# Regrouping the prompt attention's TensorE order and the SyncE load order in a decoder-layer kernel

## The chip, the cores and the metric

One core of one Trainium2 chip runs the whole program. The metric is device time in microseconds (us) of one execution; before the change the median of 3 runs is 1399.51 us (1395.32 to 1402.18). The profile shown is of the execution that took 1395.32 us.

## The reference, cut to what matters

One layer of a decoder over 512 prompt tokens and 64 sample tokens (8 sequences of 8), width 1024, in float32:

```
h = rmsnorm(x);  z = h @ w_in                      # q, k, v, u, s, m, three gates
o_da = diff_attention(q, k, v)                     # 8 heads; samples also read 512 cached keys/values each
o_sg = gelu(u) * (causal_mix(rmsnorm(gelu(s))) + bias)
o_mx = cross_attention(m, mem_k, mem_v)            # 4 heads, 256 memory tokens; own memory per sample
merged = sum(sigmoid(gate_r) * (o_r @ w_branch_r)) # r = da, sg, mx
x = x + merged @ w_out
x = x + (silu(a) * b) @ w_down,  a, b = rmsnorm(x) @ w_up
y = rmsnorm(x)
```

In `_diff_attn_core` each head has two softmaxes, and their difference multiplies the values:

```
s = einsum('bqhcd,bkhcd->bchqk', q, k) * DA_DK ** -0.5 + bias
s = where(dist >= 0, s, NEG_INF);  p = softmax(s)
a = p[:, 0] - lam * p[:, 1];       o = rmsnorm(a @ v, subln_g) * (1 - lam_init)
```

## The kernel before, in words

All 576 tokens lie as columns, channels on partitions. A weight matrix is streamed as panels of 128x1024 (512 KB). Each panel is split into a high and a low float32r part: ScalarE writes `w_hi` (L694), VectorE writes `w_lo` (L1167), and TensorE runs 48 matmuls of 288 columns (8 steps k; high*high, high*low, low*high; two halves; L1869). Two slots (even and odd panels) hold `w_raw`, `w_hi`, `w_lo` and the accumulators. So the split of panel p+2 starts when panel p is done, and the load of a panel may start when the `w_lo` of the panel two earlier is done (`load_w`, L506).

Every engine's program is written out in order; semaphores tie them. Three stages matter here.

**Prompt attention under the panels of `da_gate`** (8 panels, one per head). A head has four query tiles with 128, 384, 256 and 512 keys, in that order (`TILE_ORDER`); 32 tiles in all. Per tile n: TensorE makes the two score blocks (`p_score`, L2024); VectorE adds the bias and takes the minimum (`p_logits`, L1382, two instructions); ScalarE takes the exponentials (`p_exps`, L842, two); VectorE combines the two (`p_combine`: L1392, L1394, L1400, into `a_p`); TensorE transposes `a_p` (`p_turn_probs`, L2034); ScalarE copies the result (`p_turned`, L851); TensorE multiplies by the values (`p_values`, L2043). `p_step(q)` is called after each of a panel's 8 steps k, with q = 8c + k, and says which of these stand there. On VectorE the order is fixed: `p_logits(n + 1)` stands in front of `p_combine(n)`. The tail of the attention runs behind the first two panels of the next stage. `p_turn_out` transposes a head's output (4 transposes, at every q divisible by 8).

**Sample attention under the 24 panels from `sg_branch` to `zm`.** Time is counted in units g of half a panel; `S_UNIT` gives the unit at which each of the 8 samples starts, and `sample_step(g)` puts its scores at unit S-1, its transposes at S+1, the values at S+2, and so on. Each sample reads 2 MB of keys (`key_pages`, two slots `k_even`, `k_odd`) and 2 MB of values (`value_pages`, one slot `v_pg`). SyncE (queue SP) issues these and the weight panels in an order sorted from the list `orders`; each entry then waits for its own slot. An entry that waits holds all that stand behind it.

**`da_proj` (8 panels), then the samples' memory attention.** VectorE evaluates panel n with gate n, read back from DRAM (`load_gate`, two slots `gate` and `scaled`); its instruction (L1510) frees the accumulator and the gate slot, and stands behind the `w_lo` of panel n+2 in VectorE's order. SyncE also loads here the memory keys and values of the first two samples (`km_pg`, `vm_pg`, 1 MB each) and the prompt's own (`kmT`, `vm_nat`, 1 MB each).

## Time and profile before

| what | value |
|---|---|
| runs | 1395.32, 1399.51, 1402.18 us |
| profiled execution, its time | 1395.32 us |
| its span | 1393.5 us |
| PE (TensorE) busy | 1319.4 us, 95% of the span |
| DVE (VectorE) busy | 667.9 us, 48% |
| ACT (ScalarE) busy | 524.2 us, 38% |
| mean granted TensorE clock | 0.984 |
| HBM | 129 GB/s over the span |
| chain that ended last | PE 61%, issue 30%, DVE 4%, DMA 2%, ACT 2% |

PE is the matmul engine, PEld its weight loads (they overlap). SPq is SyncE's queue of DMA issues. Matmuls are pipelined, so a matmul's duration is longer than the distance from its start to the next one's. The granted clock is given as a share of full speed; full speed is 2.4 GHz and the lower level is 1.2 GHz. "Issue" in the chain is time in which the engine waited for nothing that the profile shows.

### The profile page before, as it was taken

Reading aid. Unit: us, or ns where it says so; the run is one execution under the profiler, and the core shown is the slowest. Engines: PE = TensorE matmul, PEld = TensorE weight load, DVE = VectorE, ACT = ScalarE, POOL = GpSimd, SP = SyncE. Lnnn points to the kernel's source line nnn. Section 1 sums busy time; section 2 is a strip of 40 time slices with the busy share of each in tenths; the row PEclk is TensorE's granted clock in tenths of the full one; section 3 lists DMA queues with packets and bytes.
Section 4 is the critical chain, followed back from the end, with each engine's and each line's share of the span. In section 5 each row is a group of like instructions: output and inputs, shape, how many; then the busy total and the mean of one; then the engine's idle time right before and its main releaser. Section 6 shows DMA issues by size and latency. Waiting matters only on the chain.

```text
span 1393.5 us, 25871 instructions
## 1 busy us (share of the span) xinstructions
PE 1319.4 (95%) x9982; PEld 1237.4 (89%) x9982; DVE 667.9 (48%) x1172; ACT 524.2 (38%) x1009; POOL 52.1 (4%) x106
## 2 busy tenths in 40 slices
PE   5889999999899999999897899999899999999995
PEld 4789999999788888888895579999899999999995
DVE  5453232233466532222333333447888888863334
ACT  5342322222477722222312342235555555552221
POOL 1010000000001010000000000000000000000000
PEclk9999999999999999999999999999999999999998
DMA  5355221624122196867277602222122222212221
GB/s 201 122 173 189 85 83 63 203 98 145 67 72 86 59 307 208 276 197 244 78 239 288 256 29 78 77 89 91 69 103 100 90 90 90 91 61 91 91 90 68
DMA packets 82079, 178.96 MB, mean 128 GB/s; under 512 B 5870, under 2 KB 40942, under 8 KB 80983
## 3 DMA queue, kind: packets, MB, share of 16 engines
q1 hardware_dynamic: 80246, 170.90, 35.7%
q0 software_dynamic: 1760, 7.08, 1.5%
q8 instruction: 49, 0.80, 0.2%
q14 instruction: 24, 0.19, 0.0%
HBM read 166.13 MB, written 14.18 MB: 129 GB/s over the span
## 4 chain that ended last, share of the span: by engine, by line
PE 61%; issue 30%; DVE 4%; DMA 2%; ACT 2%; POOL 0%; SPq 0%; POOLq 0%; DVEq 0%; ACTq 0%
PE acc L1869 49%; PE ps L2024 2%; DMA vm_pg<-mem_v 2%; PE ps L2043 2%; PE ps L2097 1%; PE ps L2074 1%; DVE w_lo L1167 1%; PE acc L2239 1%; ACT w_hi L694 1%; PE ps L2034 1%; PE ps L1896 1%; PE ps L1989 1%; PE acc L2219 1%; DMA b_sel<-bias_select 1%; PE acc L2191 0%
## 5 line engine op out<-in xcount | busy, mean ns | idle before, releaser
L1167 DVE TENSOR_TENSOR w_lo<-w_raw,w_hi 128x1024 fp32r<-128x1024 f32 x144 | 176.7, 1228 | 411.3 <-ACT w_hi L694 410.4
L1869 PE MATMUL acc<-h_hi,w_hi 128*128 128x288 f32 x1152 | 258.8, 306 | 1.8 <-issue 0.8
L1869 PE MATMUL acc<-h_lo,w_hi 128*128 128x288 f32 x1152 | 247.8, 297 | 0.0
L1869 PE MATMUL acc<-h_hi,w_lo 128*128 128x288 f32 x1152 | 247.6, 296 | 0.0
L694 ACT ACTIVATE w_hi<-w_raw 128x1024 fp32r<-128x1024 f32 x144 | 151.6, 1054 | 186.5 <-PE acc L1869 107.4
L1869 PEld LDWEIGHTS acc<-h_hi,w_hi 128*128 128x128 f32 x1152 | 182.8, 189 | 9.5 <-issue 6.6
L1869 PEld LDWEIGHTS acc<-h_lo,w_hi 128*128 128x128 f32 x1152 | 185.1, 189 | 0.0
L1869 PEld LDWEIGHTS acc<-h_hi,w_lo 128*128 128x128 f32 x1152 | 185.0, 189 | 0.0
L2293 PE MATMUL acc<-xs_hi,w_hi 128*128 128x288 f32 x352 | 105.0, 298 | 5.3 <-DVE w_lo L1591 4.2
L2293 PE MATMUL acc<-xs_lo,w_hi 128*128 128x288 f32 x352 | 105.3, 299 | 0.0
L2293 PE MATMUL acc<-xs_hi,w_lo 128*128 128x288 f32 x352 | 105.3, 299 | 0.0
L2293 PE MATMUL acc<-xs_hi,w_lo_b 128*128 128x288 f32 x264 | 78.0, 296 | 0.0
L2293 PE MATMUL acc<-xs_lo,w_hi_b 128*128 128x288 f32 x264 | 77.8, 295 | 0.0
L2293 PE MATMUL acc<-xs_hi,w_hi_b 128*128 128x288 f32 x264 | 77.5, 294 | 0.0
L2320 PE MATMUL acc<-g_lo,w_hi 128*128 128x288 f32 x352 | 76.3, 298 | 0.0
L1869 PE MATMUL acc<-m_hi,w_hi 128*128 128x256 f32 (+1 forms) x256 | 66.6, 301 | 7.9 <-DVE w_lo L1167 3.3
L2293 PEld LDWEIGHTS acc<-xs_hi,w_hi 128*128 128x128 f32 x352 | 67.2, 191 | 5.8 <-DVE w_lo L1591 4.4
L2293 PEld LDWEIGHTS acc<-xs_lo,w_hi 128*128 128x128 f32 x352 | 67.1, 191 | 0.0
L2293 PEld LDWEIGHTS acc<-xs_hi,w_lo 128*128 128x128 f32 x352 | 67.1, 191 | 0.0
L2320 PE MATMUL acc<-g_hi_main,w_hi 128*128 128x288 f32 x304 | 65.6, 297 | 0.0
L2320 PE MATMUL acc<-g_hi_main,w_lo 128*128 128x288 f32 x304 | 65.4, 296 | 0.0
L1869 PE MATMUL acc<-m_lo,w_hi 128*128 128x256 f32 (+1 forms) x256 | 64.7, 294 | 0.0
(317 smaller groups left out, 2358.1 us busy)
## 6 DMA issues: line engine op xcount, KB each, us to landing
w_raw<-w_stream SPq DMA_DIRECT2D x166, 512.0 KB, 3.3
v_pg<-cache_v SPq DMA_DIRECT2D x32, 512.0 KB, 5.6
w_raw_b<-w_stream SPq DMA_DIRECT2D x22, 512.0 KB, 3.9
k_even<-cache_k SPq DMA_DIRECT2D x16, 512.0 KB, 6.2
k_odd<-cache_k SPq DMA_DIRECT2D x16, 512.0 KB, 6.8
km_pg<-mem_k SPq DMA_DIRECT2D x8, 1024.0 KB, 7.2
vm_pg<-mem_v SPq DMA_DIRECT2D x8, 1024.0 KB, 7.9
x_sb<-xT SPq DMA_DIRECT2D x8, 576.0 KB, 9.3
```

The costliest lines, as they stand in the source:

```text
L694: nc.scalar.activation(w_hi[:, u, :], w_raw[:, u, :], ACT.Copy).then_inc(w_hi_done, 1)
L1167: nc.vector.tensor_tensor(w_lo[:, u, :], w_raw[:, u, :], w_hi[:, u, :].bitcast(F32), ALU.subtract)\
L1869: last = nc.tensor.matmul(acc[a][:, c, 0:n], w[:, u, k * P:(k + 1) * P], x[:, k0 + k, c * n:(c + 1) * n], start=start and k == 0 and t == ...
L1896: last = nc.tensor.transpose(bank(4 + u)[:, j * P:(j + 1) * P], turn[:, u, j * P:(j + 1) * P], ident)
L1989: nc.tensor.matmul(bank(4 + u)[:, j * P:(j + 1) * P], s_nat[:, j, n * P:(n + 1) * P], sg_w[:, n, :], start=True, stop=True)
L2024: last = nc.tensor.matmul(bank(4 + c)[:, 0:w], qT[rows, h, i * P:(i + 1) * P], kT[rows, h, 0:w], start=True, stop=True)
L2034: last = nc.tensor.transpose(bank(6)[:, j * P:(j + 1) * P], a_p[:, m, j * P:(j + 1) * P], ident)
L2043: last = nc.tensor.matmul(bank(7)[:, i * DV:(i + 1) * DV], aT_p[:, m, j * P:(j + 1) * P], v_nat[:, j, h * DV:(h + 1) * DV], start=j == 0, ...
L2074: last = nc.tensor.matmul(bank(4 + c)[rows, 0:HK], q_blk[:, h, :], k_slot[e][:, h, c * HK:(c + 1) * HK], start=lane == 0, stop=lane == 1)
L2097: last = nc.tensor.matmul(bank(7)[rows, 0:256], pT_s[:, j * P + 32 * g:j * P + 32 * g + 32], v, start=j == 0, stop=j == PAGES)
L2293: last = nc.tensor.matmul(pair_bank(j, s), w[:, k * P:(k + 1) * P], x[:, k, X_KIND[j], :], start=BANK_START[j] and k == 0 and t == 0, stop ...
L2320: last = nc.tensor.matmul(acc[a][:, c, 0:HT], w[:, u, k * P:(k + 1) * P], x[:, c * HT:(c + 1) * HT], start=start and k == 0 and t == 0, st ...
```

## The change

The order in which `p_step` places the attention's pieces on TensorE changes, `S_UNIT` moves four samples by one unit, and SyncE's load order changes in two stages. No instruction of TensorE, VectorE, ScalarE or GpSimd is added or removed. In `p_step` a tile's pieces stood at even steps (score of a later tile, then the values of an earlier one) and odd steps (the transpose); now all stand at odd steps: transpose of tile n, values of tile n-1, score of tile n+2.

```diff
--- before.py
+++ after.py
@@ -86,7 +86,7 @@
 P_STEP = 2 * TILES_P + 1
 
 
-S_UNIT = (2, 7, 13, 18, 24, 29, 35, 40)
+S_UNIT = (2, 7, 13, 19, 24, 30, 36, 41)
 S_UNITS = 2 * 24
 
 
@@ -607,17 +607,16 @@
             sp.wait_ge(p_pv, TILES_P)
             sp.wait_ge(v_zero, 1)
             value_pages(0)
-            orders = [(2 * c - 2.5, "w", c) for c in range(2, 24)]
-            orders += [(S_UNIT[b] - 6 if b > 1 else 2.5, "k", b) for b in range(1, NB)]
+            sp.wait_ge(p_oss, HEADS)
+            key_pages(1)
+            orders = [(2 * c - 1, "w", c) for c in range(2, 24)]
+            orders += [(S_UNIT[b] - 6 if b > 2 else S_UNIT[0], "k", b) for b in range(2, NB)]
             orders += [(S_UNIT[b] - 3, "v", b) for b in range(1, NB)]
             for at_unit, kind, n in sorted(orders):
                 if kind == "w":
                     load_w(FIRST["sg_branch"] + 2 + n, n % 2)
                 elif kind == "k":
-                    if n == 1:
-                        sp.wait_ge(p_oss, HEADS)
-                    else:
-                        sp.wait_ge(s_scores, n - 1)
+                    sp.wait_ge(s_scores, n - 1)
                     key_pages(n)
                 else:
                     sp.wait_ge(s_pv, n)
@@ -638,23 +637,26 @@
                 sp.dma_start(vm_pg[:, e], mem_v[bass.ds(b, 1)].rearrange("a (m p) n -> (a p) m n", p=P))\
                     .then_inc(vm_loaded[e], 16)
 
-            for n in range(2):
-                load_w(FIRST["da_proj"] + 2 + n, n)
             sp.wait_ge(gate_stored, 16 * KT)
             sp.wait_ge(s_oout, NB)
             load_gate(0)
             load_gate(1)
-            for n in range(2, KT):
-                load_w(FIRST["da_proj"] + 2 + n, n % 2)
-                load_gate(n)
-                if n % 2 == 0 and n < 6:
-                    mem_keys(n // 2 - 1, n // 2 - 1)
-                elif n < 6:
-                    mem_values(n // 2 - 1, n // 2 - 1)
+            sp.wait_ge(o_lo_done, 2 * KT)
+            for e in range(2):
+                load_w(FIRST["da_proj"] + 2 + 2 * e, 0)
+                load_gate(2 + 2 * e)
+                load_w(FIRST["da_proj"] + 3 + 2 * e, 1)
+                load_gate(3 + 2 * e)
+                mem_keys(e, e)
+                mem_values(e, e)
+            load_w(FIRST["da_proj"] + 6, 0)
+            load_gate(6)
+            load_w(FIRST["da_proj"] + 7, 1)
+            load_gate(7)
             sp.wait_ge(early_stored, 48)
-            sp.wait_ge(o_lo_done, 2 * KT)
             sp.dma_start(kmT[:, :, :], mkT_out.rearrange("(k p) n -> p k n", p=P)).then_inc(kv_loaded, 16)
             sp.dma_start(vm_nat[:, :, :], mv_out.rearrange("(m p) n -> p m n", p=P)).then_inc(kv_loaded, 16)
+            stream(FIRST["da_proj"] + 8, FIRST["mx_branch"] + 2)
 
             mem_keys(2, 0)
             with sp.Fori(1, NB // 2 - 1) as i:
@@ -2047,12 +2049,14 @@
             def p_step(q):
 
                 n = (q - 3) // 2
-                if q % 2 == 0 and q // 2 + 1 < TILES_P:
-                    p_score(q // 2 + 1)
+                if q == 1:
+                    p_score(1)
                 if q % 2 and 0 <= n < TILES_P:
                     p_turn_probs(n)
-                if q % 2 == 0 and 4 <= q <= 2 * TILES_P + 2:
-                    p_values(q // 2 - 2)
+                if q % 2 and 0 < n <= TILES_P:
+                    p_values(n - 1)
+                if q % 2 and 0 <= n < TILES_P - 2:
+                    p_score(n + 2)
                 if q % 8 == 0 and 0 <= q // 8 - 2 < HEADS:
                     p_turn_out(q // 8 - 2)
```

The first place is TensorE in the second and third panel steps of the prompt attention. `ps<-kT,qT` is a score, `ps<-cst,a_p` a transpose, `ps<-v_nat,aT_p` a product with the values, and `acc<-h_..` the panel's matmuls. Before:

```order
1021 L2034 MATMUL ps<-cst,a_p 128x128 [waits p_a]
1022 L1869 MATMUL acc<-h_hi,w_hi 128x288 x2
1023 L1869 MATMUL acc<-h_lo,w_hi 128x288 x2
1024 L1869 MATMUL acc<-h_hi,w_lo 128x288 x2
1025 L2024 MATMUL ps<-kT,qT 128x512 [waits p_logit]
1026 L2024 MATMUL ps<-kT,qT 128x512
1027 L2043 MATMUL ps<-v_nat,aT_p 128x128 [waits p_aT]
1028 L1869 MATMUL acc<-h_hi,w_hi 128x288 x2
1029 L1869 MATMUL acc<-h_lo,w_hi 128x288 x2
1030 L1869 MATMUL acc<-h_hi,w_lo 128x288 x2
1031 L2034 MATMUL ps<-cst,a_p 128x128 [waits p_aT,p_a]
```

The same place of the changed program, from one transpose to the next:

```order
1028 L2036 MATMUL ps<-cst,a_p 128x128 [waits p_aT,p_a]
1029 L2036 MATMUL ps<-cst,a_p 128x128 x2
1030 L2045 MATMUL ps<-v_nat,aT_p 128x128 [waits p_aT]
1031 L2026 MATMUL ps<-kT,qT 128x512 [waits p_logit]
1032 L2026 MATMUL ps<-kT,qT 128x512
1033 L1871 MATMUL acc<-h_hi,w_hi 128x288 x2
1034 L1871 MATMUL acc<-h_lo,w_hi 128x288 x2
1035 L1871 MATMUL acc<-h_hi,w_lo 128x288 x2
1036 L1871 MATMUL acc<-h_hi,w_hi 128x288 x2
1037 L1871 MATMUL acc<-h_lo,w_hi 128x288 x2
1038 L1871 MATMUL acc<-h_hi,w_lo 128x288 x2
1039 L2036 MATMUL ps<-cst,a_p 128x128 [waits p_aT,p_a]
```

A score and the values of an earlier tile stood between two transposes with panel matmuls on both sides. Now the score stands right behind a transpose and the values, and only the twelve panel matmuls of two steps lie between it and the next transpose.

The second place is SyncE in `da_proj`. `w_raw` is a weight panel, `gate` and `scaled` are the two gate slots. Before:

```order
371 L629 DMA gate<-gate_d 128x576 [waits s_oout,gate_stored]
372 L629 DMA scaled<-gate_d 128x576
373 L506 DMA w_raw<-w_stream 128x1024 [waits w_lo_done]
374 L629 DMA gate<-gate_d 128x576 [waits acc_free0]
375 L633 DMA km_pg<-mem_k 128x2048
376 L506 DMA w_raw<-w_stream 128x1024 [waits w_lo_done]
377 L629 DMA scaled<-gate_d 128x576 [waits acc_free1]
378 L638 DMA vm_pg<-mem_v 128x2x1024
```

And now:

```order
369 L628 DMA gate<-gate_d 128x576 [waits s_oout,gate_stored]
370 L628 DMA scaled<-gate_d 128x576
371 L506 DMA w_raw<-w_stream 128x1024 [waits w_lo_done,o_lo_done]
372 L628 DMA gate<-gate_d 128x576 [waits acc_free0]
373 L506 DMA w_raw<-w_stream 128x1024 [waits w_lo_done]
374 L628 DMA scaled<-gate_d 128x576 [waits acc_free1]
375 L632 DMA km_pg<-mem_k 128x2048
376 L637 DMA vm_pg<-mem_v 128x2x1024
377 L506 DMA w_raw<-w_stream 128x1024 [waits w_lo_done]
```

The first weight row of each piece is another panel: before it is panel 4 of `da_proj` (2 and 3 stand ahead of the gates), now it is panel 2. Panel 4 is the last row of the second piece, behind gate 3 and both memory pages.

The third place is SyncE at the start of the sample attention, behind the first values (`v_new` ends them); the rows between the pieces read the page numbers. Before:

```order
124 L539 DMA v_new<-vs_out 8x1024
125 L506 DMA w_raw<-w_stream 128x1024 [waits w_lo_done]
126 L524 TENSOR_LOAD pages [waits p_oss]
...
141 L530 DMA k_odd<-cache_k 128x8x128
142 L506 DMA w_raw<-w_stream 128x1024 [waits w_lo_done]
143 L524 TENSOR_LOAD pages [waits s_pv]
```

And now:

```order
124 L539 DMA v_new<-vs_out 8x1024
125 L524 TENSOR_LOAD pages [waits p_oss]
...
140 L530 DMA k_odd<-cache_k 128x8x128
141 L524 TENSOR_LOAD pages [waits s_scores]
...
156 L530 DMA k_even<-cache_k 128x8x128
157 L506 DMA w_raw<-w_stream 128x1024 [waits w_lo_done]
158 L524 TENSOR_LOAD pages [waits s_pv]
```

The first weight panel there (panel 4 of the stage) stood ahead of the keys of sample 1; now it stands behind the keys of samples 1 and 2.

## Rows read from the trace of the kernel before

**Rows 1.** Windows: stretch, its length, busy time (instructions) by engine, PEclk, DMA share, GB/s.

```profile
366.00:484.00 118.00, 114.38 (x786) 93.48 (x787) 73.60 (x250) 81.71 (x248) 9.83 (x21) 0.99 0.18 63
484.00:686.00 202.00, 201.92 (x1798) 178.34 (x1797) 53.83 (x89) 49.08 (x98) 14.27 (x42) 1.00 0.69 225
686.00:749.00 63.00, 55.41 (x418) 53.97 (x422) 28.27 (x35) 15.56 (x21) 1.71 (x3) 0.97 0.62 213
690.00:694.00 4.00, 4.00 (x20) 4.00 (x20) 4.00 (x7) 2.13 (x4) 0.00 (x0) 0.57 0.73 268
54.00:66.00 12.00, 9.95 (x82) 9.71 (x83) 5.57 (x7) 4.71 (x9) 0.00 (x0) 1.00 0.26 87
```

**Rows 2.** Chain of work that ended last: start us, us, what.

```profile
148.94 51.21 PE acc L1869 x384
...
516.27 3.40 PE acc L1869 x24
...
689.62 52.96 PE acc L1869 x384
```

**Rows 3.** Groups of instructions on DVE, 366 to 484 us: busy us, mean ns; idle before.

```profile
L1400 DVE SCALAR_TENSOR_TENSOR a_p<-logit_p,small 128x128 f32<-128x128 f32 (+3 forms) x32 | 17.7, 552 | 0.9
L1382 DVE CUSTOM_DVE_ANT_0 logit_p<-ps,square 128x128 f32<-128x128 f32 (+3 forms) x32 | 14.4, 488 | 9.6 <-PE ps L2024 9.5
L1382 DVE CUSTOM_DVE_ANT_0 logit_p<-ps,rms_b 128x128 f32<-128x128 f32 (+3 forms) x32 | 14.4, 487 | 7.4 <-PE ps L2024 7.4
L1167 DVE TENSOR_TENSOR w_lo<-w_raw,w_hi 128x1024 fp32r<-128x1024 f32 x8 | 9.8, 1225 | 13.6 <-ACT w_hi L694 13.6
L1394 DVE TENSOR_SCALAR small<-small 128x1 f32<-128x1 f32 x32 | 8.7, 273 | 1.2
...
L1392 DVE RECIPROCAL small<-small 128x1 f32<-128x1 f32 x32 | 5.1, 161 | 11.5 <-ACT logit_p L842 11.5
```

**Rows 4.** Timeline of PE inside one panel of `da_gate`: start us, us, what.

```profile
378.83 0.43 PE L1869 MATMUL acc<-h_hi,w_lo 128*128 128x288 f32 x2
379.19 0.49 PE L2024 MATMUL ps<-kT,qT 64*128 64x128 f32 x4
...
384.22 0.43 PE L1869 MATMUL acc<-h_hi,w_lo 128*128 128x288 f32 x2
384.49 0.60 PE L2034 MATMUL ps<-cst,a_p 128*128 128x128 f32 x4
384.85 0.51 PE L1869 MATMUL acc<-h_hi,w_hi 128*128 128x288 f32 x2
385.19 0.42 PE L1869 MATMUL acc<-h_lo,w_hi 128*128 128x288 f32 x2
```

**Rows 5.** Timeline of SyncE's queue, start of the sample attention.

```profile
488.81 1.91 SPq L537 DMA_DIRECT2D v_pg<-cache_v  x4
490.77 0.37 SPq L539 DMA_DIRECT2D v_new<-vs_out  x1
491.43 0.37 SPq L506 DMA_DIRECT2D w_raw<-w_stream  x1
494.39 5.98 SPq L530 DMA_DIRECT2D k_odd<-cache_k  x4
500.71 1.30 SPq L506 DMA_DIRECT2D w_raw<-w_stream  x1
```

**Rows 6.** DMA issues, windows 688:699, 500.6:502.5, 776.9:778.2, 732:743: KB each, us to landing.

```profile
w_raw<-w_stream SPq DMA_DIRECT2D x1, 512.0 KB, 3.3
...
w_raw<-w_stream SPq DMA_DIRECT2D x1, 512.0 KB, 6.3
...
w_raw<-w_stream SPq DMA_DIRECT2D x2, 512.0 KB, 12.2
...
kmT<-mkT_out SPq DMA_DIRECT2D x1, 1024.0 KB, 8.2
vm_nat<-mv_out SPq DMA_DIRECT2D x1, 1024.0 KB, 10.6
```

**Rows 7.** Groups of the whole span, and one evaluation of `da_proj` from the timeline.

```profile
L694 ACT ACTIVATE w_hi<-w_raw 128x1024 fp32r<-128x1024 f32 x144 | 151.6, 1054 | 186.5 <-PE acc L1869 107.4
...
706.52 0.75 DVE L1510 SCALAR_TENSOR_TENSOR scaled<-scaled,acc 128x576 f32<-128x576 f32 x1
```

## The prediction

> **What bounds the kernel now.** The page's first part and the windows by stage come first: TensorE is busy for 114.38 of 118 us in the prompt attention, for 201.92 of 202 us in the sample attention, and for 55.41 of 63 us around `da_proj` [rows 1]. The first two stages are full, so any new wait of TensorE there is added whole, and any saved switching is gained whole. The chain of waits gives the price of a panel: 384 matmuls, eight panels, in 51.21 us, so 6.40 us a panel and 0.133 us a matmul; the eight panels of `da_proj` take 52.96 us because they begin at the low clock [rows 2]. Its first 4 us run at a granted clock of 0.57 after TensorE stood still; that costs 52.96 - 51.21 = 1.75 us. Then the timeline of each edited stage says who is late if something moves.
>
> The sum is made against the profiled execution (1395.3 us, span 1393.5). It is the lowest of three runs; the median is 4.2 us above it. I add the sum to the median, since the new kernel will be judged by a median too.
>
> **Part 1, the order in `p_step`.** The amount of work is the same; what moves is the distance between a score and the transpose that waits behind it. VectorE runs the logits of tile n+2 in front of the combination of tile n+1. Before, the score of tile n+2 stood one cluster earlier on TensorE, and the values, four panel steps and a transpose lay between it and the transpose of n+1. Now the score of n+2 is the last piece of the cluster, and the next transpose (n+1) waits for a combination that stands behind the logits of that very score. What covers the chain is twelve panel matmuls: 12 x 0.133 = 1.60 us [rows 2].
>
> The chain itself, as a mean over the four tile widths: two logits 2 x 0.487, then 0.161 + 0.273 + 0.552 for the combination, 1.96 us [rows 3]. In the timeline neighbouring VectorE instructions overlap a little and each handover between engines costs about as much or a little more; I add 0.05. So 2.01 us against a cover of 1.60: TensorE stands 0.41 us in each of about 30 gaps (32 tiles, none at the very start and end), 12.3 us. In every fourth gap the four output transposes stand as well: four transposes lengthen a pattern by 385.19 - 384.22 - 0.53 (four panel matmuls) = 0.43 us [rows 4], which covers that gap's wait: 7 x 0.37 = 2.6 off. The first score that waits (tile 1) now stands behind one more panel step while the attention starts up: 0.8 off. 12.3 - 2.6 - 0.8 = 8.9, **taken as +9 us**. ScalarE's part (the exponentials of n+1) is done a tile earlier and is not on this chain.
>
> The unseen part is TensorE's own switching. A score that follows the panel begins 379.19 - 378.83 = 0.36 us after a pair whose usual distance is 0.27, so entering costs 0.09 [rows 4]; leaving may cost the same. If clustering saved both in all 32 tiles it would give back 6 us; if it added as much it would cost 6. The score still follows something of another kind and precedes the panel, so I take 0. Ends for part 1: +3 and +16 (9 plus 6, and 1 for ScalarE being late now and then).
>
> A rule that would give another result: the stage could lose its clock, because TensorE would now stop briefly every 4 us. The row nearest to that is the stretch from 54 to 66 us, where TensorE was busy for 9.95 of 12 us with gaps behind each panel, at a granted clock of 1.00 [rows 1]. Ten per cent of small gaps should not do more. The Trainium skill (TensorE: Matmul & The Clock Gate, "A second HAM failure mode: psum-queue depth-cycling") describes a kernel in which TensorE idles briefly between groups of matmuls so often that its clock swings between the levels; by that rule the clock would swing here, and by the trace it does not. It is priced as a rival below.
>
> **Part 2, the first loads of the sample attention.** Nothing is added; one weight panel falls back behind two sets of keys. Reading the page numbers and issuing the keys keeps SyncE busy from 491.8 to 500.4: about 2.6 us of register loads, then 5.98 of issues [rows 5]. Twice that from 491.1 on puts the load of weight panel 4 at about 508.5 instead of 491.43. A weight load issued right behind keys landed after 6.3 us [rows 6], so it lands at 514.8. Its split takes 1.05 + 1.23 us [rows 3, 7], ready at 517.1; TensorE wants it at 516.27 [rows 2]: 0.8 us late. Panel 5 follows the first values' reload (2.6 + 2.3 us of SyncE), issued at 513.8, landing at about 521; ScalarE's exponentials of sample 1 stand behind its split, and TensorE wants their result at 519.7 (after 516.27 + 3.40). With 1.05 for the split and about 0.9 for the exponentials (an estimate: 520 columns against the split's 1024 in 1.05, and a second short instruction) they come at 523, some 2.3 us after the transposes that the first wait has moved. Together **+3 us**; ends 0 (keys issue faster, both hide) and +6 (each a whole landing later). After that SyncE has caught up. The rest of the new list puts each weight load no later than a unit before its split; the shifts in `S_UNIT` move whole steps to other places of a stage that TensorE fills anyway. Cover: the second slot of each kind. I take 0 +/- 1 for both.
>
> **Part 3, the loads of `da_proj`.** Panels start at 689.62; the first takes 8.15 us (6.40 + 1.75), so panels end at 697.8, 704.2, 710.6, 717.0. Weight panels 2 and 3 now are issued at 694 and 701 and land in 3.3 to 4 us [rows 6]: in time for 704.2 and 710.6. Panel 3's split and the evaluation of panel 1 are ready at 705.0 + 1.05 + 1.23 + 0.75 = 708.1 [rows 3, 7]. Only then gate 3 is issued, then 2 MB of memory keys and values, then weight panel 4. In the trace the same amount (a weight panel, a gate and two transfers of 1 MB) had its last byte landed 10.6 us after the last issue [rows 6]. So panel 4 lands at 718.7, is split and the evaluation of panel 2 (which stands behind that split and frees the accumulator) is done at 718.7 + 3.03 = 721.8. TensorE wanted to start at 717.0: 4.8 us late, and 1.75 more at the low clock.
>
> Panel 5's weights follow in 3.8 us and hide under panel 4, which ends at 721.8 + 8.15 = 730.0; gate 5 goes out at 729.1, then two more pages, then panel 6: landed 739.7, ready 742.8, against 736.4: 6.4 us late, and again 1.75. Panel 7 hides. The stage ends at 742.8 + 8.15 + 6.40 = 757.4 instead of 742.6: **+15 us** (4.8 + 1.75 + 6.4 + 1.75 = 14.7). Ends: with a landing of 9.1 us, if the queue is as fast as with many pages in it, +12; with 12.1, as much on the other side, +18. The wait on `o_lo_done` in front costs nothing: it ends at 694. Then the samples' memory attention starts while `kmT`, `vm_nat` and two weight panels are still under way: +0.5 (0 to 1), as its own page loads wait for its own scores anyway.
>
> The order inside the queue carries this part. The two weight loads issued behind pages and the activations at 777 us took 12.2 us to land where a lone one takes 3.3 [rows 6], so a load waits for what is ahead of it. The Trainium skill (DMA: Bandwidth & Descriptors, "Queues, rings and completion order") says that descriptors of one ring are consumed in order but that completion is not first in, first out for an issuing engine; where a later load could overtake, part 3 would go to about 0. By the 12.2 us it does not here.
>
> **Sum.** 9 + 3 + 15 + 0.5 = 27.5: 1395.3 becomes 1422.8 as a profiled execution like this one, **1427 us** on the median.
>
> **Rivals.**
> 1. Loads overtake or the pages land at once: parts 2 and 3 hide, part 1 stays. 1399.5 + 9 + 2 = 1411. For it: the DMA share in the stage is 0.62 [rows 1], so there is room in total; against it: SyncE itself issues in order, and the landing of 12.2. 10%.
> 2. Part 1 hides: VectorE's chain is covered, because handovers overlap more than I think, and only the loads cost. 1399.5 + 18.5 = 1418. Against it: VectorE's logits stand in front of the combination in its program. 12%.
> 3. The clock swings in the prompt attention. If half of its 118 us ran at half speed, +30 more at least: 1457. 4%.
> 4. The other side: the change pays. TensorE switches kinds at 32 places less and saves 0.18 us in each, 6 us, if the chain from score to transpose is hidden as in rival 2 and the loads as in rival 1; decided by whether the gap between clusters is at least as long as the chain (1.60 against 2.01). 1399.5 - 6 = 1393.5. 3%.
> 5. Nothing measurable: gains and small waits cancel. 3%.
>
> **How the numbers follow.** Forecast 68%, rivals 10, 12, 4, 3, 3%. A measurement of this kernel tells about 0.5%, 7 us, from no change. Slower by more: 68 + 10 + 12 + 4 = 94%, less one for rivals that fall short: 0.93; within 0.5%: 0.04; faster: 0.03. The parts' ends add to +15 and +41; rival 1 lies at 1411. The range is 1409 to 1441.
>
> **What would show it.** In the prompt attention the wait of TensorE for `a_p` (L1400) appears, some 0.4 us about thirty times, largest before the transpose of a tile with 256 keys; the stage's 118 us [rows 1] grow to about 127. In `da_proj` there are exactly two large waits for `w_lo` or for the evaluation, in front of panels 4 and 6, 5 and 6 us long, each followed by some microseconds at the low clock. At the start of the sample attention waits of 1 to 3 us in front of panel 4 and the transposes of sample 1. The forecast is wrong if that stage stays as long as it was, or if panel 4 of `da_proj` starts on time.

## The result, and the profile after

The changed kernel takes 1438.45 us (median of 4 runs, 1437.15 to 1443.91); the kernel before, run beside it, takes 1399.68 us (4 runs). The ratio is 1.0288, 95% interval 1.0251 to 1.0325: slower by 38.8 us. The forecast was 1427, its range 1409 to 1441.

| what | before | after |
|---|---|---|
| profiled execution, its time | 1395.32 us | 1437.26 us |
| its span | 1393.5 us | 1435.4 us |
| PE busy | 1319.4 us, 95% | 1332.8 us, 93% |
| DVE busy | 667.9 us | 666.9 us |
| ACT busy | 524.2 us | 524.8 us |
| mean granted TensorE clock | 0.984 | 0.975 |
| chain that ended last | PE 61%, DVE 4%, DMA 2% | PE 50%, DVE 7%, DMA 6% |

VectorE and ScalarE are as busy as before, as they should be when nothing is added. Of the 41.9 us of span, 28.5 are time in which TensorE is idle (74.1 us before, 102.6 after). Its busy time grew by 13.4 us for the same matmuls; the slow ones behind three long waits, priced below, are a part of that. Lines are two to four further down in the new kernel: L1869 is L1871, L2024 is L2026, L2034 is L2036, L1400 is L1402, L1510 is L1512.

I cut both traces at the same events. "Start-up" runs to the last seven panels ahead of `da_gate` (336 matmuls, from 318.50 us before and 319.97 after). The row of the prompt attention runs from there to the first score of the samples, so it holds these seven panels (44.8 us in both) and the attention. The sample attention runs to `da_proj`'s first matmul, and so on:

| stage | before | after | difference | predicted |
|---|---|---|---|---|
| start-up, not edited | 318.5 | 320.0 | +1.5 | 0 |
| prompt attention | 169.9 | 180.2 | +10.3 | +9 |
| sample attention | 201.3 | 210.2 | +9.0 | +3 |
| `da_proj`, 8 panels | 53.0 | 67.1 | +14.1 | +14.7 |
| end of the panels to first score of the prompt's memory attention | 39.3 | 45.8 | +6.5 | +0.5 |
| rest | | | +0.5 | 0 |

The start-up is no effect of the change: it took 318.5 to 325.8 us in the profiled executions of this study, whichever kernel ran.

The windows of the new kernel, which answer to [rows 1] (same columns):

```profile
366.00:495.00 129.00, 118.86 (x781) 93.45 (x780) 73.86 (x250) 82.61 (x249) 9.82 (x21) 0.99 0.17 58
495.00:707.00 212.00, 205.44 (x1805) 181.52 (x1803) 53.65 (x89) 50.45 (x99) 13.13 (x42) 0.98 0.66 214
707.00:778.00 71.00, 57.45 (x392) 56.48 (x396) 22.46 (x27) 12.25 (x16) 0.41 (x2) 0.90 0.44 155
...
536.00:540.00 4.00, 4.00 (x19) 3.92 (x18) 1.17 (x3) 0.00 (x0) 0.00 (x0) 0.50 0.43 135
...
400.00:480.00 80.00, 75.66 (x506) 59.42 (x504) 45.14 (x155) 53.91 (x167) 6.99 (x15) 1.00 0.19 66
742.00:746.00 4.00, 3.44 (x14) 3.44 (x15) 1.26 (x2) 0.00 (x0) 0.00 (x0) 0.57 0.60 200
762.00:766.00 4.00, 3.92 (x16) 3.93 (x17) 0.78 (x2) 0.00 (x0) 0.00 (x0) 0.50 0.66 150
```

The first three lines are the three edited stages: TensorE, 97% busy in the first and all but full in the second before, now stands for 10 us of 129 and for 6.6 of 212. The lines at 0.50 to 0.57 are the matmuls right behind three long waits. The 80 us of the attention, in which TensorE is idle for 4.34 us (0.42 before), keep a clock of 1.00.

The waits of TensorE in the new kernel, its weight loads and its matmuls from 370 to 500 us, then its matmuls from 500 to 790 us (line waited at, released by: us in total, times, longest):

```profile
PEld ps L2036 <- DVE a_p L1402: 11.7, 24, 0.8
...
PE ps L2036 <- DVE a_p L1402: 4.2, 8, 0.5
...
PE acc L1871 <- DVE scaled L1512: 10.2, 3, 5.0
PE ps L2186 <- ACT p_mb L979: 9.8, 1, 9.8
PE acc L1871 <- DVE o_da_lo L1483: 3.7, 1, 3.7
PE ps L2089 <- ACT square L898: 3.6, 1, 3.6
PE ps L2116 <- DVE o_s L1450: 2.6, 2, 2.2
```

The first line is the wait that was predicted. A transpose loads `a_p` as its weights, so the wait shows at the weight load: 24 times, three a head, 0.49 us on average. Only the longest of the three, in front of the tile with 256 keys, also shows as a wait of the matmul.

Before, the wait for `o_da_lo` was there with the same 3.7 us and the one for `p_mb` with 4.0; the others were not there at all. The view names only the last releaser; that weight loads stand behind four of them is seen in the chain.

**Prompt attention.** The chain of the new kernel over one head (start us, us, what):

```profile
424.47 1.08 PE ps L2026 x4
425.55 0.03 issue
425.57 0.69 DVE logit_p L1384
...
426.27 0.60 DVE logit_p L1384
...
427.00 0.29 DVE small L1396
...
427.31 0.50 DVE a_p L1402
427.81 0.04 issue
427.85 0.44 PE ps L2036 x2
...
430.38 0.43 PE ps L2017 x4
430.82 0.80 PE acc L1871 x6
431.62 0.07 issue
431.69 0.63 PE ps L2036 x4
...
440.08 1.05 PE ps L2026 x3
```

Before, this stretch of the chain was TensorE alone. Now it leaves TensorE at a score (L2026), goes through the two logits and the combination on VectorE, and returns at the next transpose (L2036). In one gap in four the four output transposes (L2017) stand between, and the chain stays on TensorE. From one head's 512-wide score (424.47) to the next's (440.08) is 15.6 us; before it was 14.16. So three gaps a head cost 0.48 each, as long as the mean wait of the weight load.

**Sample attention, `da_proj`, and what follows.** The chain of the new kernel again:

```profile
525.54 7.91 DMA w_raw<-w_stream
...
534.78 0.72 ACT square L898 x2
...
535.54 1.12 PE ps L2089 x4
536.66 0.21 PE ps L2090
536.87 5.12 PE acc L1871 x24
...
599.79 7.33 DMA w_raw<-w_stream
...
609.42 0.35 DVE o_s L1450
609.77 0.05 issue
609.82 0.27 PE ps L2116
...
710.39 8.15 PE acc L1871 x48
...
730.29 9.16 DMA w_raw<-w_stream
...
751.08 7.89 DMA w_raw<-w_stream
...
772.50 8.46 DMA w_raw<-w_stream
```

Each of these loads is a weight panel issued right behind 2 MB of other data: behind the values of sample 1 and of sample 4, twice behind `km_pg` and `vm_pg`, and (772.50) behind `kmT` and `vm_nat`. They took 7.3 to 9.2 us where a lone one takes 3.3 [rows 6]. Landing late is not yet a wait, though. Behind the values of every sample from 1 to 7 stands a weight panel; the five that no wait follows landed after 6.6 to 9.2 us too, and in the kernel before the load at 491.43 [rows 5] stands behind 2 MB of values and took 7.5 us:

```profile
w_raw<-w_stream SPq DMA_DIRECT2D x1, 512.0 KB, 7.5
```

What decides is how much time is left until the panel is needed. The timeline of TensorE has the two waits of L2116 one by one:

```profile
528.23 0.27 PE L2116 MATMUL ps<-cst,o_s 64*128 64x64 f32 x1 [0.35 <-DVE o_s L1450]
...
609.82 0.27 PE L2116 MATMUL ps<-cst,o_s 64*128 64x64 f32 x1 [2.25 <-DVE o_s L1450]
```

The first belongs to panel 4 of the stage, the second to panel 13.

The half panel at 536.87 takes 5.12 us, behind a wait of 3.6, where the same 24 matmuls took 3.40 before [rows 2].

The last of these loads holds nothing that TensorE needs at once. It costs on VectorE. The timeline of VectorE in the new kernel (start us, us, what; in brackets idle before and its releaser):

```profile
782.12 1.23 DVE L1169 TENSOR_TENSOR w_lo<-w_raw,w_hi 128x1024 fp32r<-128x1024 f32 x1 [10.39 <-ACT w_hi L696]
783.26 0.75 DVE L1512 SCALAR_TENSOR_TENSOR scaled<-gate,acc 128x576 f32<-128x576 f32 x1
...
784.72 1.22 DVE L1169 TENSOR_TENSOR w_lo<-w_raw,w_hi 128x1024 fp32r<-128x1024 f32 x1
785.85 0.75 DVE L1512 SCALAR_TENSOR_TENSOR scaled<-scaled,acc 128x576 f32<-128x576 f32 x1
```

The panels of `da_proj` were done at 777.5, the evaluation of panel 6 had been possible since 771, but both evaluations stand in VectorE's program behind splits of weights that landed at 781. The first maximum of the memory attention stands behind them, and TensorE stands 9.8 us.

### The profile page after: what moved, and what is told of

Its sections match the earlier page's. It is cut to its first block, busy times and chain, and to the rows that moved or that the text cites. A ratio compares the mean times of both kernels' runs of the same rounds, so it can differ in the third digit from the quotient of the medians.

```text
span 1435.4 us, 25874 instructions
## 1 busy us (share of the span) xinstructions
PE 1332.8 (93%) x9982; PEld 1245.0 (87%) x9982; DVE 666.9 (46%) x1172; ACT 524.8 (37%) x1009; POOL 49.9 (3%) x106
## 4 chain that ended last, share of the span: by engine, by line
PE 50%; issue 30%; DVE 7%; DMA 6%; ACT 3%; SPq 2%; POOL 0%; POOLq 0%; DVEq 0%; ACTq 0%
PE acc L1871 39%; DMA w_raw<-w_stream 4%; PE ps L2026 2%; DVE logit_p L1384 2%; ACT w_hi L696 2%; DMA vm_pg<-mem_v 2%; DVE w_lo L1169 1%; PE ps L2045 1%; PE ps L2101 1%; PE ps L2036 1%; PE acc L2243 1%; DVE a_p L1402 1%; SPq L530 1%; PE ps L2078 1%; SPq L524 1%
## 5 line engine op out<-in xcount | busy, mean ns | idle before, releaser
L1871 PE MATMUL acc<-h_hi,w_hi 128*128 128x288 f32 x1152 | 257.9, 305 | 1.8 <-issue 0.8
L1871 PE MATMUL acc<-h_lo,w_hi 128*128 128x288 f32 x1152 | 248.6, 297 | 0.0
L1871 PE MATMUL acc<-h_hi,w_lo 128*128 128x288 f32 x1152 | 248.5, 297 | 0.0
L1871 PEld LDWEIGHTS acc<-h_hi,w_hi 128*128 128x128 f32 x1152 | 183.9, 190 | 22.2 <-issue 18.3
L1871 PEld LDWEIGHTS acc<-h_lo,w_hi 128*128 128x128 f32 x1152 | 185.8, 189 | 0.0
L1871 PEld LDWEIGHTS acc<-h_hi,w_lo 128*128 128x128 f32 x1152 | 185.7, 189 | 0.0
L1871 PE MATMUL acc<-m_hi,w_hi 128*128 128x256 f32 (+1 forms) x256 | 66.8, 301 | 7.9 <-DVE w_lo L1169 3.4
L1871 PE MATMUL acc<-m_hi,w_lo 128*128 128x256 f32 (+1 forms) x256 | 65.0, 294 | 0.0
```

Source lines behind the costliest of these rows:

```text
L1871: last = nc.tensor.matmul(acc[a][:, c, 0:n], w[:, u, k * P:(k + 1) * P], x[:, k0 + k, c * n:(c + 1) * n], start=start and k == 0 and t == ...
```

## The experiments

Stage lengths are read between the same events as in the table above; "da_proj's stretch" is from its first matmul to the first score of the prompt's memory attention (92.3 before, 112.9 after: the sum of two rows of the table). In the kernels whose `da_proj` is not edited it lies between 92.3 and 94.2, and the row of the prompt attention between 169.8 and 171.2 where that is not edited; smaller differences of one profile say nothing. The profiled execution of a kernel is one of its runs and can lie at the edge of them, so stage lengths come from the profile and the verdict from the medians. Where no ratio is given, the kernel ran once.

**The three parts, each alone.** First only the edit of `p_step`, as in the diff of the change.

> The kernel before with the new order of p_step alone. Theory (VectorE's logits stand in front of the combination that the next transpose waits for): the 8 heads grow from 14.16 to 15.60 us each as in the changed kernel, +10 us in all, 1409 to 1411 on a median of 1399.7. Rival (the parts of the change push each other, and the stage alone would hide it): under +4 us. No part of the computation is left out.

Measured: 1413.35 us, ratio 1.0091 [1.0066, 1.0116]. The attention takes 181.3 us, `da_proj`'s stretch 92.8. That is the theory's cost, 2.4 us above its range and within the spread of the four runs (1409.9 to 1415.49).

Then only `S_UNIT` and the sample attention's list.

> The kernel before with the new S_UNIT and the new load order of the sample attention alone. Theory: +9 us (two places, panel 5 of the stage and panel 13, whose weights stand behind keys or values), as in the changed kernel's trace. Rival (the 9 us come from the prompt attention running late into this stage): +3 us or less.

Measured: 1408.6 us, ratio 1.0067 [1.0042, 1.0092]; the sample attention takes 209.7 us, with the same two late loads (7.77 and 7.95 us in the chain).

Then only the load order from `da_proj` on.

> The kernel before with the new load order of da_proj alone. Theory: +14 us inside the eight panels (two waits of 5 us before panels 4 and 6, each with a stretch at the low clock, and small ones) and +6.5 behind them (the first two weight panels of mx_branch stand behind kmT and vm_nat, and the evaluations of panels 6 and 7 behind their splits): +20 to +21 in all. Rival (my sum of the prediction, nothing behind the panels): +15.

Measured: 1422.15 us, ratio 1.016 [1.0132, 1.0187]; the stretch takes 114.0 us. The three ratios add up to 3.2%, against 2.9% for all together, within their intervals: the parts do not interact much.

**Why the prompt attention is longer.** The new order on TensorE, and on VectorE the combination ahead of the next logits:

```diff
+                p_combine(n)
                 ...
-                p_combine(n)
```

> The kernel before with the new p_step, and VectorE's combination of tile n put in front of the logits of tile n+1. If the wait is VectorE's order and nothing else, TensorE's waits for a_p go and the time returns to that of before, 1396 to 1403, with about +10 removed. If the cost is TensorE's change between kinds of matmul in one cluster, it stays at +8 to +10. If the exponentials come to stand on the chain instead, +3 to +6.

Measured: 1401.09 us, ratio 1.0013 [0.9996, 1.0029]; the attention takes 170.2 us, and no wait for `a_p` is left. So the clustering itself costs nothing and saves nothing: what cost 10 us was that VectorE's program served the pieces in the old order. Its chain, with twelve panel matmuls in a row and a transpose directly behind:

```profile
402.29 0.85 PE ps L2024 x4
403.13 1.79 PE acc L1869 x12
404.92 0.11 PE ps L2034
```

**Which part of the sample attention's list.** Keys of samples 1 and 2 early, weights as before:

```diff
+            sp.wait_ge(p_oss, HEADS)
+            key_pages(1)
             orders = [(2 * c - 2.5, "w", c) for c in range(2, 24)]
-            orders += [(S_UNIT[b] - 6 if b > 1 else 2.5, "k", b) for b in range(1, NB)]
+            orders += [(S_UNIT[b] - 6 if b > 2 else -1, "k", b) for b in range(2, NB)]
             ...
```

> The kernel before, only with the keys of samples 1 and 2 issued in a row ahead of weight panel 4 of the sample attention; S_UNIT and the other places as before. Read: first score of the samples to da_proj's first matmul, 201.3 us before, 208.8 with the whole new list (e2), 210.2 in the changed kernel. Theory (one late panel 5 at the start, with a stretch at the low clock): +5 to +6, about 207. Rival (the loss is spread over the stage): +1 to +2.

Measured: 1400.69 us, the stage 201.5 us. The early keys alone cost nothing, and that theory fell. The opposite, keys as before and only the weights' place in the list moved:

```diff
-            orders = [(2 * c - 2.5, "w", c) for c in range(2, 24)]
+            orders = [(2 * c - 1, "w", c) for c in range(2, 24)]
```

> The kernel before, only with the weight loads of the sample attention sorted one and a half units later (2c - 1). The same stretch, 201.3 us before. Theory (one weight panel in the middle, panel 13, falls behind a sample's 2 MB of values): +2 to +3, about 204, with a wait of TensorE in the middle. Rival (this sort order alone costs nothing with the old S_UNIT, since only the shifted units put both loads in one place): 201.3 to 201.8.

Measured: 1408.67 us, the stage 211.7 us, more than either theory gave. The waits of TensorE in it:

```profile
PE ps L2112 <- DVE o_s L1448: 6.0, 2, 3.6
```

The chain shows two late loads, of 7.60 and 8.81 us. They are panels 10 and 21, which carry the same number in the sorted list as the values of samples 3 and 7; a tie puts the values ahead. The stage is 10.4 us longer, and the waits are 6.0 of it. From each of them to the next transposes took 5.03 and 6.22 us where it takes 3.51 without a wait, 4.2 us more, at a granted clock (the 0.62 and 0.50 here) that fell behind both waits, of 2.42 and 3.56 us:

```profile
567.70:571.70 4.00, 3.98 (x19) 3.92 (x20) 1.09 (x4) 1.11 (x3) 0.00 (x0) 0.62 1.18 309
668.00:672.00 4.00, 3.90 (x16) 3.78 (x17) 1.18 (x5) 1.02 (x3) 0.00 (x0) 0.50 0.40 131
```

If the tie is the cause, a number only a little smaller must cure it:

```diff
-            orders = [(2 * c - 2.5, "w", c) for c in range(2, 24)]
+            orders = [(2 * c - 1.05, "w", c) for c in range(2, 24)]
```

> As e8, but the weights sorted at 2c - 1.05: the same late place, except that a weight load with the same number as a sample's values now goes ahead of them (panels 10, 13 and 21 of the stage, behind v3, v4, v7 in e8). The stretch from the samples' first score to da_proj was 211.7 us in e8, 201.3 before. Theory (a weight panel directly behind 2 MB of values is what is late): 201.3 to 202.5. Rival (any weight load issued a unit later is late): above 206.

Measured: 1397.74 us, the stage 201.3 us, as before to 0.1 us, with no load in its chain. So with the old keys and the old `S_UNIT` the ties are the whole cost of the late place. The theory as written is too wide, though: panels 5 and 8 still stand directly behind values in this list, as in the changed one, and made no wait here.

Not every tie costs either. The six ties of the two programs part by the distance to the sample before. The values have one slot, so their load waits until TensorE has used the values of that sample:

| program, panel | starts of the two samples | issue of the panel's load, against the later sample's score | wait of TensorE |
|---|---|---|---|
| weights late, 10 | 13, 18 | 2.5 us ahead | 2.42 us |
| weights late, 21 | 35, 40 | 2.5 us ahead | 3.56 us |
| changed, 13 | 19, 24 | 2.4 us ahead | 2.25 us |
| weights late, 13 | 18, 24 | 5.7 us ahead | none |
| changed, 16 | 24, 30 | 5.0 us ahead | none |
| changed, 19 | 30, 36 | 5.4 us ahead | none |

So a tie cost where five units lie between the two samples and not where six do. By moving sample 3 to unit 19 the new `S_UNIT` turned the six units in front of sample 4 into five. This is read from the traces; no run changed that alone.

Panel 5 is another case. It is no tie (5 against 4), and it stands behind the values of sample 1 also in the run with the weights late, where its load went out 2.1 us ahead of that sample's score and nothing waited. In the changed kernel the keys of sample 2 stand in front of these values as well; the load went out 3.0 us behind the score, and TensorE waited 3.6 us. Early keys alone and late weights alone do not make this wait, the two together do (it is there with the whole new list, 3.9 us).

**Which part of `da_proj`'s order.** The order of the third part, but with panels 4 and 6 ahead of the memory pages:

```diff
+            load_w(FIRST["da_proj"] + 2, 0)
             for e in range(2):
-                load_w(FIRST["da_proj"] + 2 + 2 * e, 0)
                 ...
                 load_gate(3 + 2 * e)
+                load_w(FIRST["da_proj"] + 4 + 2 * e, 0)
                 mem_keys(e, e)
                 mem_values(e, e)
-            load_w(FIRST["da_proj"] + 6, 0)
```

> The load order of da_proj as changed (e3), but weight panels 4 and 6 issued ahead of the two memory pages they stood behind. Read from the trace: da_proj's first matmul to the first score of the prompt's memory attention, 92.3 us before and 114.0 in e3. Theory (a load waits for what was issued ahead of it in the one queue): both 5 us waits and their low clock go, about 13 to 14 us less, 100 to 101. Rival (bandwidth: the pages and weights share the engines whatever the order): still above 110.

Measured: 1407.26 us, the stretch 104.0 us instead of 114.0; longer than expected by 3. Its chain still runs through a weight load in every panel, of 3.6 to 4.9 us each, about 8 us apart: load, split, evaluation, gate, next load. The waits for `scaled` shrink from 9.7 to 3.5 us, the 9.9 us in front of the memory attention stay.

Then the order of the third part, but with `mx_branch`'s two panels ahead of `kmT` and `vm_nat`:

```diff
+            stream(FIRST["da_proj"] + 8, FIRST["mx_branch"] + 2)
             sp.dma_start(kmT[:, :, :], ...)
             sp.dma_start(vm_nat[:, :, :], ...)
-            stream(FIRST["da_proj"] + 8, FIRST["mx_branch"] + 2)
```

> The load order of da_proj as changed (e3), but the first two weight panels of mx_branch issued ahead of kmT and vm_nat. Theory: the evaluation of panels 6 and 7 stands behind the splits of these two weight panels, so the time from da_proj's last matmul to the samples' first exponentials shrinks by about 6 us, and the stretch of e3 goes from 114.0 to about 108. Rival (the samples' memory attention is bound by its own page loads, so an earlier start is given back): 112 to 114.

Measured: 1411.23 us, the stretch 107.0 us, 7.0 less than with the third part alone: the two effects lie side by side. The wait in front of the memory attention falls from 9.9 to 4.6 us.

**All four repairs in the changed kernel** (combination first, weights at 2c - 2.5, weights ahead of pages, `mx_branch` ahead of the prompt's memory).

> The changed kernel with four repairs: VectorE combines tile n ahead of the logits of n+1 (e4), the weights of the sample attention sorted at 2c - 2.5 again, weight panels 4 and 6 of da_proj ahead of the pages (e5), and the first two panels of mx_branch ahead of kmT and vm_nat (e6). If the four places are the whole loss, what remains is the chain in da_proj where each weight load waits for the evaluation of the panel two earlier (about +5 us in e5): 1404 to 1407. If something else in the change costs, 1410 and more.

Measured: 1406.25 us, ratio 1.0043 [1.0025, 1.0061]. The attention takes 170.3 us and the sample attention 201.1, both as before; `da_proj`'s stretch 99.5. What is left of the loss is all in `da_proj`.

**VectorE's order instead of the queue's.** The kernel before, but VectorE evaluates panels 6 and 7 of `da_proj` ahead of the splits of `mx_branch`'s panels, and makes the last split behind the first maximum:

```diff
-                split_lo(p + 2, u)
+                if n < KT - 2:
+                    split_lo(p + 2, u)
                 ...
+                if n == KT - 2:
+                    split_lo(p + 2, u)
...
+                    if isinstance(b, int) and b == 0:
+                        split_lo(FIRST["da_proj"] + KT + 1, 1)
```

> The kernel before, with VectorE's evaluation of da_proj's panels 6 and 7 put in front of the low split of the next stage's two weight panels, and the second of these splits behind the first sample's maximum. Theory (in D the first exponentials wait for these splits, 746.8 us against the last panel's end at 742.6): they start about 2 us earlier and the page loads with them, 1.5 to 2.5 us faster. Rival (the memory attention is bound by its page loads, which do not start earlier): no change within 0.5 us.

Measured: 1396.39 us (12 runs) against 1400.33 (20 runs), ratio 0.9973 [0.9957, 0.9989]: a little faster than the kernel before, by 3.9 us, where 1.5 to 2.5 were expected. The stretch is 89.1 us, 3.2 less than before; the wait in front of the memory attention:

```profile
PE ps L2187 <- ACT p_mb L977: 1.9, 2, 1.7
```

It was 4.0 us before. So the kernel before had a small piece of the same fault, which the change made large. (This kernel's profiled execution took 1402.04 us, the slowest of its twelve.)

Last, the third part's load order alone, as above, but each panel of `da_proj` is evaluated ahead of the split of the panel two further on. SyncE's order is the same; in VectorE's program the split moves behind the evaluation:

```diff
-                split_lo(p + 2, u)
                 ...
+                split_lo(p + 2, u)
```

> da_proj's new order alone (as in e3_daproj), but VectorE evaluates each panel of da_proj ahead of the split of the panel two further on. Read by the stretch from da_proj's first matmul to the first score of the memory attention: 92.3 us before, 114.0 in e3_daproj. Theory (evaluation behind a split that waits for a late load): each gate, and with it the pages and the next weight panel on SP's queue, is released as soon as its panel has been evaluated, some 3 us earlier for panel 4, and the evaluations of panels 6 and 7 no longer stand behind the splits of mx_branch's panels, which gives back the 6.5 to 7 us behind the panels: 103 to 106 us, the chain's last maximum wait on ACT p_mb about 2 to 4 us instead of 9.9. Rival (the order of SP's queue alone, pages ahead of the weight panel, sets when a panel lands; VectorE's order is of no account): the stretch stays at 111 us or more.

Measured: 1401.2 us (10 runs), ratio 1.0008 [0.999, 1.0025]; the stretch takes 96.0 us against 114.0, and more came back than I expected. Its chain and, last, its wait in front of panel 4 in the timeline:

```profile
694.36 15.36 PE acc L1872 x96
...
711.85 9.38 DMA w_raw<-w_stream
...
723.77 13.05 PE acc L1872 x96
...
739.99 9.19 DMA w_raw<-w_stream
```

```profile
723.77 0.51 PE L1872 MATMUL acc<-o_da_hi,w_hi 128*128 128x288 f32 x2 [1.26 <-DVE w_lo L1170]
```

Panel 4's load still needs 9.38 us behind the pages. But it is issued 17.5 us after the stage's start (711.85 - 694.36) where the third part alone issued it at 20.5 (715.18 - 694.63), and panel 6's at 31.3 where it was 41.3. TensorE stands 1.3 us in front of panel 4 instead of about 5, nothing in front of panel 6, and four panels from 723.77 on take 25.9 us in all. Most of the cost of the third part (18.0 of 21.7 us) thus hung on one pair of instructions in VectorE's order: the queue's order made the loads late, and VectorE's order passed that lateness on to the gate and, through SyncE's queue, to the next load. The queue's order is not free even then. The nearer comparison is the run above, with the old queue and an exchange of the same kind: 89.1 us of stretch and a ratio of 0.9973, against 96.0 and 1.0008 here. So some 7 us of the stretch remain with the queue, an upper end, since the two exchanges are not quite the same. A kernel with this order and the other repairs, or with the new `p_step`, was not run.

## Why the prediction was right and where it was not

The sum was +27.5 us on the profiled execution, and +41.9 came. The forecast is 11 us short of the median, and the median lies inside the range, 2.5 us below its upper end. That it does is in part luck: two terms came out above their own upper ends (part 2 at +9.0 with an end of +6, the time behind the panels at +6.5 with an end of +1), and the room came from the others. By its own steps:

- **Part 1: +9, measured +10.3.** The mechanism is as predicted, down to the gap with the output transposes that waits for nothing. The step that was small is the chain against its cover: 0.41 us a gap was worked out and 0.48 stood in the trace (15.6 - 14.16, over three gaps). The waits are 24, where about thirty less one in four was summed, and the largest stands where it was predicted. Taking 0 for TensorE's switching was right: with the wait gone, the stage is 0.3 us off its old length.
- **Rival 3 (the clock swings) fell.** TensorE was busy for 75.66 of 80 us, held up in three gaps of four, at a granted clock of 1.00. The rule in the Trainium skill (TensorE: Matmul & The Clock Gate, "A second HAM failure mode: psum-queue depth-cycling") would have had the clock swing here; by this trace pauses of at most half a microsecond, at this pace, do not do it. Rival 2 (the chain hides) and rival 4 (the change pays) fell with the wait itself; the experiment with the combination first shows that even with everything hidden there was no gain to be had. Rival 5 (nothing measurable) fell with the ratio.
- **Part 2: +3, measured +9.0.** The 0.8 us in front of panel 4 came as 0.35. Two steps failed. The first: at panel 5 only the wait was priced. Counted from the shifted start of the stage, its load was issued at 513.7 (513.8 predicted), landed at 521.7 (521 predicted) and the exponentials were done at 523.7 (523 predicted); the wait is 3.6 us. But TensorE came out of it at half its clock: 1.7 us in the half panel behind and 0.7 in the four transposes (1.12 against 0.44), for which the prediction had no term, though it had one for the same thing in `da_proj`. The second: "the rest of the new list puts each weight load no later than a unit before its split; I take 0 +/- 1". A unit was enough only where nothing stood in front. Panel 13 ties with the values of sample 4, landed 7.3 us after its issue, and cost 2.25 us. The same step took the shifts in `S_UNIT` for harmless, and by the table of ties it was such a shift that took a unit from this panel. I had compared due times and not read what stands directly ahead of each weight in the sorted order.
- **Part 3, panels: +14.7, measured +14.1.** The two large waits stand where they were predicted, in front of panels 4 and 6: 4.83 us (4.8 predicted) and 4.97 (6.4 predicted), with a small third of 0.35. The low clock costs 1.75 behind the first (panels 4 and 5 took 14.55 us less 12.80), as predicted, and 2.2 behind the second. The landing was mis-sized, and at panel 4 two errors cancel. The row gives 10.6 us from the issue of `vm_nat`, the last transfer [rows 6]; I counted them from the issue of the gate, 1.3 us earlier than the panel's own load. From its own issue panel 4 landed after 9.2 us, which is 10.5 from the gate's, so that its wait is right to 0.03 us by luck. Panel 6 landed after 7.9 us, 9.2 from the gate's, and its wait was predicted 1.4 us too long.
- **Part 3, behind the panels: +0.5, measured +6.5.** This is the largest miss. The step said that the memory attention starts while `kmT`, `vm_nat` and two weight panels are still under way. It missed that VectorE needs those two weight panels before it may do its last two evaluations. The first exponentials came 77.4 us after the stage's start instead of 57.2; 14.1 of these 20.2 us are the panels, 6.1 the splits. From there on the stretch was 0.5 us longer; that is all that the prediction had a term for. The experiments with `mx_branch`'s panels first (-7.0 us) and with the evaluation ahead (the wait down to 4.6) show the cause.
- **Rival 1 (loads overtake) fell.** The five weight panels behind 2 MB in the chain landed after 7.3 to 9.2 us; none overtook. The statement in the Trainium skill (DMA: Bandwidth & Descriptors, "Queues, rings and completion order") that completion is not first in, first out for an issuing engine is not contradicted by that, but for loads of this size spread alike nothing of it was to be had here.
- Start-up added 1.5 us that belong to no edit.

In part 3 the prediction had the evaluation behind the split in its times (718.7 + 3.03) and said that the order inside the queue carries the part. That is half of it. With the same queue and VectorE's two instructions exchanged the stretch is 3.7 us longer than before, and 7 us longer than with the old queue and a like exchange, instead of 21.7. Putting either order right takes most of its wait away: the cost needs the two together.

## What to carry to other kernels

When the order on one engine or queue is changed, write beside it the order of every engine that serves it, and look for an instruction that needs nothing late but stands behind one that does: here a combination behind the next tile's logits, and an evaluation behind a split, accounted for most of the loss in two of three stages. In a sorted list of loads read the neighbour directly ahead of each small, urgent load, ties included, give it the landing time of everything in front of it, and ask what that neighbour itself waits for before it is issued; and price each wait of several microseconds together with the slow matmuls that follow it.

## What the runs showed of the hardware

- The same 512 KB load landed after 3.3 us alone [rows 6] and after 6.6 to 9.4 us directly behind 2 MB on the same queue.
- Behind waits of 3.6, 4.8 and 5.0 us TensorE's granted clock was 0.50 to 0.57 over the next 4 us, that is for most of them the lower level of 1.2 GHz. Between them and the short waits the length alone did not decide: behind 2.42 us it was 0.62 (weights late, 567.7 to 571.7 us), behind 2.25 us (changed kernel, 609.8 to 613.8) and 2.83 us (whole new list, 601.8 to 605.8) it was 1.00. Behind a wait of 1.26 us (the last experiment, 724 to 728 us) it was 1.00 too. The Trainium skill (TensorE: Matmul & The Clock Gate, "HAM oscillation — how this bites in real kernels") tells of a kernel in which each wait for the next load is followed by matmuls at the low clock; the three long waits behind late loads here agree, the waits of 2.25 and 2.83 us behind late loads do not.
- Moving 32 scores to another place in TensorE's program changed the stage by 0.3 us (170.2 against 169.9, where kernels without the edit have 169.8 to 171.2), so interrupting a run of panel matmuls for a score cost nothing that could be seen here.
